# Reordered input projection, row loads, seam norms and chunk banks in a hybrid decoder layer

## What was changed

Projection order, v straight after f, and the decays (ScalarE's program; `act_sq`, `act_rs`, `act_scale` are the steps of a norm):

```diff
@@ pe_in_tile(t)
+            for s in range(4):
+                p = all_banks.take(pe, ('v', t, s), vtk_set(t, s))
...
             pe.wait_ge(d_win[3](0))
+            for j in (14, 15, 16, 17):
+                pe_in(t, j)
+            if t == 0:
+                pe_start()
+            for j in (18, 19):
+                pe_in(t, j)
+        def pe_start():
+            for s in range(2):
+                pe_norm('mem', 0, s, all_banks)
+            pe.wait_ge(d_sc(0))
+            for g in range(2):
+                p = all_banks.take(pe, ('ah', g), ah_set(g))
...
+        def act_v(t, s):
+            act.wait_ge(v_mm(t, s))
+            if t:
+                act.wait_ge(o_mm(t - 1, 3)); act.wait_ge(z_mm(t - 1, 3))
+            act.e.activation(out=vtk[:, s, :], in_=banks.of('v', t, s)[:, :], func=AF.Copy).then_inc(vtk_set.tick(t, s), 1)
@@ act_tile(t)
             for j in (6, 7, 8, 9):
                 act_in(t, j)
...
+            act_ln(t, 0)
+            act_ln(t, 1)
...
+            act_exp(t, 0)
+            act_v(t, 0)
+            act_ln(t, 2)
+            act_exp(t, 1)
+            act_v(t, 1)
+            act_ln(t, 3)
+            act_exp(t, 2)
+            act_v(t, 2)
+            act_exp(t, 3)
+            act_v(t, 3)
+            if t:
+                act_scale(*nx[0])
             for j in (14, 15, 16, 17):
                 act_in(t, j)
@@ dve_tile(t)
-            dve_v(t, 0)
-            dve_v(t, 1)
             dve_decay(t, 2)
-            dve_v(t, 2)
             dve_decay(t, 3)
-            dve_v(t, 3)
```

Banks: everything in the mixers that took `all_banks` takes `mix_banks`, but the chunk outputs take `o_banks`:

```diff
+        mix_banks = Rotation(banks, [0, 1, 2, 3, 4, 5])
+        o_banks = Rotation(banks, [6, 7])
@@ pe_chunk_out(t, cc)
-            pO = all_banks.take(pe, ('o', t, cc), t1_set(t, cc))
+            pO = o_banks.take(pe, ('o', t, cc), t1_set(t, cc))
```

First rows: rows 2 and 3 of tile 0 and the two memory row blocks have buffers of their own, and the weights wait for a row:

```diff
+        x0 = [Region(nc, conv_at + 4096 * i, conv_at + 4096 * (i + 1))("x0_%d" % i, [128, 1024]) for i in range(2)]
+        xmem = xr[1:3]
@@ pool_program()
+            pool.wait_ge(d_x0[0](0))
-            for i, (a, b) in enumerate(((0, 768), (768, 1280), (1792, 2560), (1280, 1792))):
+            for i, (a, b) in enumerate(((0, 768), (768, 1280), (1280, 1792), (1792, 2560))):
                 pool.e.dma_start(out=win[:, :, a:b], in_=cols(w_in, a, b)).then_inc(d_win[i].tick(0), 16)
...
+            pool.wait_ge(ah_T(1))
             pool.e.dma_start(out=wout[:], in_=w_out.rearrange("(k p) n -> p k n", p=128)).then_inc(d_wout.tick(0), 16)
@@ sp_program()
             sp_xn('n1', 0, 1)
+            for s in (2, 3):
+                sp.e.dma_start(out=x0[s - 2][:], in_=rows_of(x_tok, 0, s)).then_inc(d_x0[s - 2].tick(0), 16)
             sp.e.dma_start(out=cst_tok[:], in_=sconv[:, :]).then_inc(d_sc.tick(0), 16)
-            sp_xn('n1', 0, 2)
-            sp_xn('n1', 0, 3)
-            sp_xn('mem', 0, 0)
-            sp_xn('mem', 0, 1)
+            for s in range(2):
+                sp.e.dma_start(out=xmem[s][:], in_=mem[s * 128:(s + 1) * 128, :]).then_inc(d_mem.tick(s), 16)
```

Seam: tile 3 weaves in the sample's norm and three of the n2 norms of tile 0 (the sample's rows go to hTs instead of hT); the fourth is loaded ahead of the feed-forward weights, and the residual rows (3, 3) go to a buffer of their own:

```diff
+        ahead = [[('n1', t + 1, s) for s in range(4)] for t in range(3)] + [[('n1', 4, 0)] + [('n2', 0, s) for s in range(3)]]
@@ pe_program()
             for s in range(4):
                 for c in range(2):
                     pe_out(3, s, c)
-                pe_norm('n2', 0, s, all_banks)
+                if s == 0:
+                    pe_norm('n2', 0, 3, all_banks)
@@ sp_program()
             for s in range(3):
                 sp_xr(3, s)
-            sp_xn('n2', 0, 0)
-            sp_xn('n2', 0, 1)
+            sp_xn('n2', 0, 3)
+            sp_xr(3, 3)
...
             for r in range(5, 8):
                 sp_up(r)
             sp_x1(3, 0)
-            sp_xr(3, 3)
             sp_x1(3, 1)
-            sp_xn('n2', 0, 2)
-            sp_xn('n2', 0, 3)
             sp_x1(3, 2)
             sp_x1(3, 3)
```

More of the change, by code:

```diff
@@ L288, in program @@
         norm_no = {e: n for n, e in enumerate(norms)}
-        first = [e for e in norms if e != ('n2', 4, 0) and not (e[0] == 'n2' and e[1] > 0)]
+        begin = {('n1', 0, 2): x0[0], ('n1', 0, 3): x0[1], ('mem', 0, 0): xmem[0], ('mem', 0, 1): xmem[1]}
+        first = [e for e in norms if e != ('n2', 4, 0) and not (e[0] == 'n2' and e[1] > 0) and e not in begin]
+        lead = {e: (e[0], e[1], e[2] // 2 * 2) for e in norms}
+        lead.update({('n2', 0, 0): ('n1', 4, 0), ('n2', 0, 1): ('n2', 0, 1), ('n2', 0, 2): ('n2', 0, 1), ('n2', 0, 3): ('n2', 0, 3)})
+        ahead = [[('n1', t + 1, s) for s in range(4)] for t in range(3)] + [[('n1', 4, 0)] + [('n2', 0, s) for s in range(3)]]
         xn_no = {e: n for n, e in enumerate(first)}
@@ L337, in pe_in_tile @@
                 ins.then_inc(v_mm.tick(t, s), 1)
+            pe.wait_ge(d_win[3](0))
+            for j in (14, 15, 16, 17):
[10 more added lines that the diff above has]
+                p = all_banks.take(pe, ('ah', g), ah_set(g))
+                for j in range(16 * g, min(22, 16 * g + 16)):
+                    ins = pe.e.transpose(out=p[:, (j % 16) * 32:(j % 16 + 1) * 32], in_=cst_tok[0:32, j * 128:(j + 1) * 128], identity=cst[0:32, 0:32])
+                ins.then_inc(ah_T.tick(g), 1)
         def pe_in_sample():
@@ L367, in pe_pool @@
         def pe_pool(t, c):
-            p = all_banks.take(pe, ('pool', t, c), pool_set(t, c))
+            p = mix_banks.take(pe, ('pool', t, c), pool_set(t, c))
             pe.wait_ge(d_wbd(3)); pe.wait_ge(pool_dve(t, c, 'd'))
@@ L393, in pe_katr @@
         def pe_katr(t, c2):
-            pb = all_banks.take(pe, ('kA', t, c2), kAk_set(t, c2))[:].bitcast(BF16)
+            pb = mix_banks.take(pe, ('kA', t, c2), kAk_set(t, c2))[:].bitcast(BF16)
             pe.wait_ge(decay_set(t, 3))
@@ L404, in pe_chunk_scores @@
             cs = slice(cc * 128, (cc + 1) * 128)
-            pS = all_banks.take(pe, ('sc', t, cc), pt_set(t, cc))
+            pS = mix_banks.take(pe, ('sc', t, cc), pt_set(t, cc))
             pe.wait_ge(decay_set(t, 3))
@@ L411, in pe_chunk_state @@
         def pe_chunk_state(t, cc):
-            pZ = all_banks.take(pe, ('z', t, cc), sf_set(t, cc, 0))
+            pZ = mix_banks.take(pe, ('z', t, cc), sf_set(t, cc, 0))
             pe.wait_ge(kAk_set(t, cc // 2)); pe.wait_ge(vtk_set(t, cc))
@@ L430, in pe_onorm @@
         def pe_onorm(t, cc):
-            p = all_banks.take(pe, ('on', t, cc), onr_set(t, cc, 0))
+            p = mix_banks.take(pe, ('on', t, cc), onr_set(t, cc, 0))
             pe.wait_ge(osq_set(t, cc))
@@ L437, in pe_out @@
                 return
-            p = all_banks.take(pe, ('out', t, s, c), xo_set(t, s, c))
+            p = mix_banks.take(pe, ('out', t, s, c), xo_set(t, s, c))
             pe.wait_ge(d_wout(0)); pe.wait_ge(pool_set(t, 1)); pe.wait_ge(mixh_set(t, s)); pe.wait_ge(mixa_set(t, 1))
@@ L846, in act_tile @@
         def act_tile(t):
-            nx = t + 1
+            nx = ahead[t]
             for j in (0, 1, 2, 3, 4, 5):
                 act_in(t, j)
-            act_sq('n1', nx, 0)
-            if nx < 4:
-                act_sq('n1', nx, 1)
+            if t:
+                act_sq(*nx[0])
+                act_sq(*nx[1])
             for j in (6, 7, 8, 9):
                 act_in(t, j)
+            if t == 0:
+                for s in range(2):
+                    act_sq('mem', 0, s)
+            act_ln(t, 0)
+            act_ln(t, 1)
+            if t == 0:
+                act_rs('mem', 0, 0, 2)
+                for s in range(2):
+                    act_scale('mem', 0, s)
+            else:
+                act_rs(*nx[0], 2)
+            act_exp(t, 0)
[8 more added lines that the diff above has]
+            act_v(t, 3)
+            if t:
+                act_scale(*nx[0])
             for j in (14, 15, 16, 17):
                 act_in(t, j)
-            act_ln(t, 0)
-            act_ln(t, 1)
-            act_rs('n1', nx, 0, 2 if nx < 4 else 1)
+            if t == 0:
+                act_sq(*nx[0])
+                act_sq(*nx[1])
             act_in(t, 18)
-            act_exp(t, 0)
             act_in(t, 19)
[L864 to L871, removed]
+            if t == 0:
+                act_rs(*nx[0], 2)
+                act_scale(*nx[0])
+            act_scale(*nx[1])
             if t == 0:
@@ L914, in act_in_sample @@
             act.e.activation(out=s_qxT[:], in_=banks.of('in', 4, 'qx')[:, 0:256].rearrange("p (c t) -> p c t", c=2), func=AF.Copy).then_inc(in_set.tick(4, 'qx'), 1)
+            act.wait_ge(v_mm(4, 0))
+            act.e.activation(out=s_vtk[:], in_=banks.of('v', 4, 0)[:, :], func=AF.Copy).then_inc(vtk_set.tick(4, 0), 1)
             act.wait_ge(in_set(4, 'f'))
@@ L1027, in act_program @@
             act_scale('n1', 0, 3)
[L1028 to L1034, removed]
+            for t in range(4):
                 act_tile(t)
             act_in_sample()
-            act_sq('n2', 0, 0)
-            act_sq('n2', 0, 1)
+            act_sq('n2', 0, 3)
+            act_rs('n2', 0, 3, 1)
+            act_scale('n2', 0, 3)
             act_decay_sample()
```

(21 more changed lines are left out.)

144 lines of the change are left out of this document (60 added, 84 removed).

## The program it belongs to

```python
h = rmsnorm(x, ln1_g)
proj = h @ w_in                                   # 1024 -> 2560
u, q, fp, i, g, qx = jnp.split(proj, SPLITS, axis=-1)   # 256, 512, 512, 512 (v), 512, 256
o_pool, new_pool = pool_mixer(u, pool_hist, pos0, pool_w, pool_scale)
# log_f = log(lb + (1-lb) sigmoid(fp)); k = (1-lb) sigmoid(-fp); q = silu(q)
# S_t = diag(f_t) S_{t-1} + k_t v_t^T ; o_t = S_t^T q_t ; per-head rmsnorm, * silu(g)
o_hgrn, new_S = hgrn2_mixer(q, fp, i, g, S0, lb, onorm_g)
o_x = cross_attn(qx, mem_k, mem_v)                # 256 memory rows, mem_k/v = rmsnorm(mem) @ w_mem_kv
x = x + jnp.concatenate([o_pool, o_hgrn, o_x], axis=-1) @ w_out
h = rmsnorm(x, ln2_g)
a, b = jnp.split(h @ w_up, 2, axis=-1)            # 1024 -> 2 x 2816
x = x + (jax.nn.gelu(causal_conv3(a)) * b) @ w_down
y = rmsnorm(x, lnf_g)
```

## Baseline

| | |
|---|---|
| time, median of 3 runs | 1030.34 us (1029.38 to 1030.36) |
| the profiled execution | 1029.17 us |
| its span on the slowest core (core 3) | 1028.1 us |
| TensorE matmul busy | 837.2 us (81%) |
| VectorE, ScalarE, GpSimd busy | 547.3, 448.1, 65.2 us |
| window 0 to 50.80 us: TensorE busy | 8.93 us |
| window 165.0 to 209.5 us (mixers of tile 1): TensorE, VectorE, ScalarE busy, granted clock | 30.95, 33.36, 26.97 us, 0.85 |
| window 370.0 to 425.0 us (in the seam): TensorE busy, granted clock | 22.79 us, 0.76 |
| TensorE waits for VectorE's v (scores L378, output L441) | 10.1 us in 7 waits, 4.5 us in 3 |
| TensorE waits for VectorE's t1 (L408, L416, L388) | 9.6, 9.2, 5.6 us |
| DMA, mean busy share of the 16 DMA engines, windows up to 290.5 us | 1.04 to 1.14 |
| the same, windows 290.5 to 370.0 and 370.0 to 425.0 us | 0.51, 0.87 |

### Profiler output for the unedited kernel

One profiled execution on the slowest core, in us unless ns is written; L12 is line 12 of the kernel. 1 busy time (PEld: TensorE's weight loads), 2 busy tenths in 40 slices (PEclk: granted clock), 3 DMA queues, 4 the chain that ended last, 5 costly groups with the idle time before them and its releaser, 6 DMA issues.

```text
span 1028.1 us, 14481 instructions; the slowest of 8 cores (1013.4 to 1028.1 us)
## 1 busy us (share of the span) xinstructions
PE 837.2 (81%) x4812; PEld 409.8 (40%) x4812; DVE 547.3 (53%) x1026; ACT 448.1 (44%) x722; POOL 65.2 (6%) x91
## 2 busy tenths in 40 slices
PE   0298498798788773189757979999999999998996
PEld 0244243343433451045322434444444444444663
DVE  1237547656654752064468515666366744666453
ACT  2348546646636442146401543464135442332261
POOL 4201100100000020001133000000000000000000
PEclk9999598898889887599868989999999999999998
DMA  9999999999995269541365715010140103000013
GB/s 183 192 170 123 135 170 133 167 187 123 141 175 100 80 154 342 182 154 53 104 203 160 260 62 178 28 41 2 65 140 1 42 1 136 29 1 2 2 44 115
DMA packets 72024, 117.66 MB, mean 114 GB/s; under 512 B 3895, under 2 KB 49606, under 8 KB 70512
## 3 DMA queue, kind: packets, MB, share of 16 engines
q0 software_dynamic: 43104, 38.31, 29.4%
q1 hardware_dynamic: 28848, 78.43, 23.9%
HBM read 123.19 MB, written 44.95 MB: 164 GB/s over the span
## 4 chain that ended last, share of the span: by engine, by line
PE 63%; DMA 11%; DVE 9%; ACT 8%; issue 6%; SPq 2%; DVEq 0%; ACTq 0%; POOL 0%; POOLq 0%
PE ps L676 15%; PE ps L639 13%; PE ps L643 12%; PE ps L318 10%; PE ps L441 5%; DMA x_d<-sb_xr 4%; DMA sb_xn<-x_tok 3%; PE ps L656 2%; ACT sb_hb L741 1%; PE ps L312 1%; DMA sb_xn<-mem 1%; ACT sb_E L786 1%; SPq L1653 1%; ACT sb_hb L755 1%; DVE sb_mixT L1210 1%
## 5 line engine op out<-in xcount | busy, mean ns | idle before, releaser
L639 PE MATMUL ps<-sb_hT,sb_wup 128*128 128x512 bf16 x704 | 174.7, 393 | 3.7 <-DVE sb_hT L1078 3.7
L643 PE MATMUL ps<-sb_hT,sb_wup 128*128 128x512 bf16 x704 | 168.9, 383 | 1.3 <-DVE sb_mT L1377 1.1
L676 PE MATMUL ps<-sb_wdn,sb_mT 128*128 128x512 bf16 x704 | 157.0, 382 | 0.1
L976 ACT ACTIVATE sb_cbuf<-ps,sb_prm 128x512 f32<-128x512 f32 x88 | 68.3, 776 | 189.1 <-DVE sb_mT L1377 96.5
L318 PE MATMUL ps<-sb_hT,sb_win 128*128 128x512 bf16 x512 | 117.1, 393 | 6.1 <-DVE sb_hT L1078 6.1
L643 PEld LDWEIGHTS ps<-sb_hT,sb_wup 128*128 128x128 bf16 x704 | 69.5, 99 | 88.7 <-issue 9.3
L639 PEld LDWEIGHTS ps<-sb_hT,sb_wup 128*128 128x128 bf16 x704 | 69.2, 100 | 87.9 <-issue 12.7
L676 PEld LDWEIGHTS ps<-sb_wdn,sb_mT 128*128 128x128 bf16 x704 | 68.7, 99 | 81.1 <-issue 3.3
L312 PE MATMUL ps<-sb_idb,sb_hb 128*128 128x128 bf16 x288 | 26.7, 249 | 80.6 <-ACT sb_hb L755 79.1
L441 PE MATMUL ps<-sb_wout,sb_mixT 128*128 128x512 bf16 x256 | 75.7, 452 | 9.8 <-DVE sb_vtk L1168 4.5
L318 PEld LDWEIGHTS ps<-sb_hT,sb_win 128*128 128x128 bf16 x512 | 51.2, 101 | 71.3 <-issue 15.1
(11 more groups left out here) (233 smaller groups left out, 974.9 us busy)
## 6 DMA issues: line engine op xcount, KB each, us to landing
up_d<-w_up POOLq DMA_DIRECT2D x22, 512.0 KB, 66.3
sb_wup<-up_d SPq DMA_DIRECT2D x11, 1024.0 KB, 19.2
sb_xn<-x_tok SPq DMA_DIRECT2D x17, 512.0 KB, 10.7
sb_xr<-x_tok SPq DMA_DIRECT2D x17, 512.0 KB, 13.3
x_d<-sb_xr SPq DMA_DIRECT2D x17, 512.0 KB, 9.6
sb_xd<-x_d SPq DMA_DIRECT2D x17, 512.0 KB, 3.5
y_tok<-sb_xd SPq DMA_DIRECT2D x17, 512.0 KB, 2.7
sb_xm<-x_d SPq DMA_DIRECT2D x12, 512.0 KB, 4.0
```

The lines of the kernel that those rows point to most:

```text
L639: ins = pe.e.matmul(pa[:, :], lhsT=wup[:, r, kk, o:o + 128], rhs=hT[:, kk, :], start=(kk == 0), stop=(kk == 7))
L643: ins = pe.e.matmul(pb[:, :], lhsT=wup[:, r, kk, 256 + o:256 + o + 128], rhs=hT[:, kk, :], start=(kk == 0), stop=(kk == 7))
L676: ins = pe.e.matmul(p[:, :], lhsT=m, rhs=wdn[:, kk, c * 512:(c + 1) * 512], start=(kk == 0), stop=(kk == 21))
L976: act.e.activation(out=cbuf[j % 3][:], in_=banks.of('a', t, j)[:, :], func=AF.Identity, scale=cw(2, j), bias=cb(j)).then_inc(c_id.tick(t, ...
```

## A guess before measuring

The prediction took TensorE to set the pace up to the seam, idle in three places; start 16, tiles 28 and seam 38 us sum to 82 us, less 10 us for DMA, giving 958 us, range 936 to 984 us.

## On the chip

Run time went down by 3.9%.

The changed kernel takes 989.71 us (median of 10 runs) against 1030.35 us of the kernel before in the same runs; the ratio is 0.9605, 95% interval 0.9591 to 0.9618. It is 40.6 us faster. The prediction said 958 us with a range of 936 to 984 us: right in direction, wrong in size.

A forecast was written before the change was run, and what follows sets the result against it.

The forecast's parts named there:

- Start: Before the first projection: four x rows loaded at once, weights held back, first weight chunk landing near 30 us; about 16 us gained.
- Tiles: Mixer part of the four tiles: earlier decays, ScalarE evicting v and own banks remove most TensorE waits; 7 us each, 28 us.
- Seam: Sample's projection after tile 3: waits of 14.33 and 25.95 us for normalised rows go, up-weights give some back; 38 us net.
- DMA: DMA near full until about 310 us: transfers that now come earlier queue there and in the sample stage; 10 us lost.

## Review

### Why the prediction was wrong in size

The main cause of the measured gain is the seam: with its part alone undone the kernel took 1009.59 us, so it is worth 19.6 of the 40.6 us by the ratios to the kernel before. The gain fell short of the forecast mainly in the four tiles, where 28 us were forecast, and the order of the projection gave 9.1 us and the split of the banks nothing. The start is worth 15.0 us (undone: 1003.92 us) and the order of the projection 9.1 us in tiles 1 to 3 (undone there: 997.80 us); the split of the banks is worth nothing (undone: 989.26 us). Each of these is known to within 2 to 4 us. The prediction had 82 us, less 10 for DMA.

- Start, forecast "about 16 us" after a first weight chunk near 30 us: borne out. The chunk took 19.59 us (estimated at 20 to 22 us), the projection began at 31.46 us in the trace, 20.0 us earlier on three cores, and the transposes moved behind g, the gate's input, gave 7.1 us back in tile 0.
- Tiles, forecast "7 us a tile: 28 us", from v made earlier and separate banks for the chunk outputs: this is the step that failed most. With the seam part undone, so that tile 3 has no extra norms, tiles 1 to 3 are together 5.3 us shorter than before (234.3 against 239.6 us) instead of 21 us. Two assumptions were wrong. First, that a wait taken from TensorE is won: at the head of the mixers of tile 2, 4.70 us of waits for VectorE's v turned into a 4.09 us wait for ScalarE's qx (the queries of the cross-attention). I had put ScalarE's two more table loads "off the path". They are on it: with g evicted by a plain copy, which needs no load of its own, the wait fell to 2.63 us and tiles 1 to 3 together by 7.4 us. Second, that the 4.78 us wait for a bank was a loss: with the eight-bank rotation put back, 14.3 us of such waits returned in one trace, other waits went, tiles 1 to 3 were some 6 us shorter, and the time was 989.26 us. In tile 1, on the same core, TensorE was idle 13.6 us with the change and 14.4 us without.
- Seam, forecast "38 us net": two waits for normalised rows were to go, and they went, and the seam is 36.2 us shorter, but this was mis-sized as a net figure. Three norms moved into tile 3 cost 5 us there, and the first up-projection became 11.1 us longer. The last was not in the sum: VectorE's first mT (the product that the down-projection reads) overwrites the residual rows, whose stores stood behind 8 MB of up-weights and took 23.5 us. In the kernel before, the up-projection began late enough for this not to show. With the stores issued ahead of the last three of the eight weight blocks the wait fell from 10.13 to 1.60 us and the kernel to 983.62 us.
- DMA, "I take 10 us for that", for transfers that come earlier and queue: a loss of about that size is there, but for another reason than the one given. GpSimd's casts of the up-weights did end later, up to shortly before the seam, yet filling the DMA's idle time at 60 to 78 us, which ends them earlier, made the kernel 3.0 us slower (993.52 us). What cost 7.3 us in the changed kernel was the place of the row stores in one engine's program, not the total.

The seam also hides what the tiles win. With g copied, and so two table loads a tile gone, tiles 1 to 3 were 7.4 us shorter and the seam 8.7 us longer: the last row load it waits for was issued no earlier (359.96 us on core 3, 357.06 us in the changed kernel), behind stores that waited for full DMA engines (share 1.02 against 0.77 from 330 to 360 us). With the stores issued early and one rotation of eight banks it was the same: on four cores tiles 1 to 3 were 6.9 us shorter, the seam 6.0 us longer, and the spans equal. On these points the Trainium skill helps to read the trace. Its page "DMA: Bandwidth & Descriptors", section "Issuing engines are not separate DMA queues", says that transfers of all issuing engines run on the same 16 DMA engines and interleave; this case agrees: in the run with g copied, from 340 to 360 us on core 3, GpSimd's queue took 73.2% of the DMA engines' time and SyncE's 28.5%, and a row store of SyncE took 14.6 us. Its page "ScalarE: Activation LUTs", section "What ACT_TABLE_LOAD costs", gives about 1283 ns for the load and about 1380 ns more for a drain. The trace has the load at 1.28 us, but in tile 2 the instruction before it ends at 233.20 us, the load begins at 233.22 us and the next function at 234.51 us, and taking the load ahead of g away shortened the wait by 1.46 us; here the measurement decides, and no drain of that size was paid.

Still open: why earlier casts made the kernel slower (tiles 0, 2 and 3 were 1.6, 1.5 and 1.5 us longer, which is where the loss lies but no cause); which of the waits in the tiles the split of the banks lengthens; and whether the 6 to 7 us that it costs in tiles 1 to 3 can be had. With stores early, eight banks in one rotation gave a ratio of 0.9511 (0.9472 to 0.9549) against 0.9534 (0.9509 to 0.9559), which shows no gain; a kernel with early casts, early stores and one rotation together, in which neither the full DMA engines nor the stores could take it back, was not run.

### What to carry to other kernels

Before a wait is booked as gain, look at what every other engine has still to do at that moment: in a stage where three engines take turns, removing one wait moves it to the next engine, and a table load on an engine that is busy for two thirds of the time can stand on the path (here ScalarE, 50.98 of 78.20 us in tile 1). When a stage gets shorter, list the buffers that the next stage overwrites and the transfers that must empty them, and issue these ahead of bulk loads that are not needed yet. Undo each part by itself: here four parts that were argued together as 82 us were worth 19.6, 15.0, 9.1 and 0 us.

### What the runs showed of the hardware

A short wait of TensorE cost more than its length. In tile 2 on core 3 the output product behind a wait of 4.09 us took 3.36 us for eight matmuls, the 1.2 GHz level; with g evicted without its function the wait was 2.63 us and the same product took 1.89 us, the 2.4 GHz level. So 1.46 us less of waiting was worth 2.9 us there. The length of the wait alone does not decide it: on core 0 of the same run a wait of 2.38 us was followed by 3.24 us for the eight, and in tile 1 of the changed kernel (core 6) a wait of 2.84 us by 3.35 us. At the first projection, after 8.32 us without a matmul, the first 16 took 409 ns each and the next 49 took 219 ns.

A load of ScalarE's tables took 1.28 us, and the next function began 0.01 us behind it.
